# A hybrid decoder layer on eight cores: weight conversions in halves, table copies and scratch zeroing placed elsewhere

## The edit

The conversions become 96 of half the rows each, two to a branch: a new step "convert" comes after the first and the middle unit of a branch, and waits for that unit's exponential. SyncE's one wait for all conversions becomes waits for as many as the next load needs. The spreading of the bias rows moves behind the `h_dram` store of block 1, the indicators behind that of block 2. The zeroing of the halves of `QA` moves ahead of the last compression copies.

```diff
@@ slot_order, branch
             yield ("exp", g, ph, j)
+            if ti in (0, len(tiles) // 2):
+                yield ("convert", g, ph, j)
...
-        for i in range(sv.shape[0] // 128):
-            conv_jobs.append((dv[i * 128:(i + 1) * 128, :], sv[i * 128:(i + 1) * 128, :]))
+        for i in range(sv.shape[0] // 64):
+            conv_jobs.append((dv[i * 64:(i + 1) * 64, :], sv[i * 64:(i + 1) * 64, :]))
...
+    converts = [s for s in ORDER if s[0] == "convert"]
@@ sp
-        for i in range(4):
-            e.wait_ge(*conv[i].at(44 + i))
+        converted(e, 16)
...
+        converted(e, 24)        # ahead of the loads of WBF and WBN
...
+        converted(e, 32)        # ahead of WO
...
+        converted(e, 64)        # ahead of FF1
...
+            if n == 0:
+                converted(e, 96)  # ahead of FF2
...
+    def converted(e, n):
+        for i in range(4):
+            e.wait_ge(*conv[i].at(n - 4 + i))
@@ pool
-        e.dma_start(out=KS0[64:128, :], in_=D["ind"][:, :]).then_inc(*ld_ind.up(0, 16))
-        e.dma_start(out=KS1[0:64, :], in_=D["ind"][:, :]).then_inc(*ld_ind.up(1, 16))
-
-        e.wait_ge(*st_row.at("s"))
-        e.dma_start(out=ebs_w.ap()...).then_inc(*st_bc.up("w", 16))
-        e.dma_start(out=ebs_s.ap()...).then_inc(*st_bc.up("s", 16))
         for stl in range(8):
             e.wait_ge(*a_hT.at(4 * stl + 2))
             e.dma_start(out=h_dram[stl]...).then_inc(*st_h[stl % 2].up(stl, 16))
+            if stl == 1:
+                e.wait_ge(*st_row.at("s"))
+                e.dma_start(out=ebs_w.ap()...).then_inc(*st_bc.up("w", 16))
+                e.dma_start(out=ebs_s.ap()...).then_inc(*st_bc.up("s", 16))
+            if stl == 2:
+                e.dma_start(out=KS0[64:128, :], in_=D["ind"][:, :]).then_inc(*ld_ind.up(0, 16))
+                e.dma_start(out=KS1[0:64, :], in_=D["ind"][:, :]).then_inc(*ld_ind.up(1, 16))
...
-            if kind == "wg":
-                for i in range(3):
-                    n = 3 * SEQ.index(g) + i
-                    if n >= 4:
-                        e.wait_ge(*conv[n % 4].at(n - 4))
-                    dv_, sv_ = conv_jobs[n]
-                    e.dma_start(out=dv_, in_=sv_).then_inc(*conv[n % 4].up(n, 16))
+            if kind == "convert":
+                n = converts.index(s)
+                e.wait_ge(*e_ex.at(s[1:4]))
+                if n >= 4:
+                    e.wait_ge(*conv[n % 4].at(n - 4))
+                dv_, sv_ = conv_jobs[n]
+                e.dma_start(out=dv_, in_=sv_).then_inc(*conv[n % 4].up(n, 16))
@@ dve
+        v.wait_ge(*st_h[0].at(6))
+        v.wait_ge(*st_h[1].at(7))
+        v.wait_ge(*st_q.at(7))
+        for b in range(2):
+            v.memset(QA[b][64:128, 0:4, :], 0.0)
+            v.memset(QA[b][0:64, 4:8, :], 0.0)
         for g in range(2):
             v.wait_ge(*c_k2.at(g))
             v.tensor_copy(KCc[...], bank(0)[...]).then_inc(*c_kco.up(g))
...
-        v.wait_ge(*st_h[0].at(6))
-        v.wait_ge(*st_h[1].at(7))
-        v.wait_ge(*st_q.at(7))
-        for b in range(2):
-            v.memset(QA[b][64:128, 0:4, :], 0.0)
-            v.memset(QA[b][0:64, 4:8, :], 0.0)
         v.memset(ebf[:, :, :], 0.0)
         v.memset(accp, 0.0).then_inc(*e_go.up())
```

More of the change, by code:

```diff
@@ L746, in pool @@
                         in_=hTs[stl % 2].rearrange("p d (u w t) -> p d u w t", u=2, w=2)[:, :, :, 0, :]).then_inc(*st_h[stl % 2].up(stl, 16))
+            if stl == 1:
+                e.wait_ge(*st_row.at("s"))
+                e.dma_start(out=ebs_w.ap().rearrange("(h r) n -> h r n", h=8),
+                            in_=rows_dram[:, 0:1536].rearrange("h (o n) -> h o n", o=1).broadcast_to([8, 128, 1536])).then_inc(*st_bc.up("w", 16))
+                e.dma_start(out=ebs_s.ap().rearrange("(h r) n -> h r n", h=8),
+                            in_=rows_dram[:, 1536:2304].rearrange("h (o n) -> h o n", o=1).broadcast_to([8, 128, 768])).then_inc(*st_bc.up("s", 16))
+            if stl == 2:
+                e.dma_start(out=KS0[64:128, :], in_=D["ind"][:, :]).then_inc(*ld_ind.up(0, 16))
+                e.dma_start(out=KS1[0:64, :], in_=D["ind"][:, :]).then_inc(*ld_ind.up(1, 16))
             if stl == 7:
```

## The program it belongs to

```python
def reference(x, ...):                     # x: (4, 4096, 1024) float32
    h = rms_norm(x, g_attn)
    z = h @ w_in                           # projections, split into q, k, v, gates
    o_fox = fox_attention(fq, fk, fv, f_logit, b_forget)     # 8 heads, causal, decay
    o_nsa = nsa_attention(...)             # compressed + selected + window branches, relative bias
    merged = sigmoid(g_a) * (o_fox @ w_br_fox) + sigmoid(g_b) * (o_nsa @ w_br_nsa)
    x = x + merged @ w_out
    h = rms_norm(x, g_mlp)
    x = x + square(relu(h @ w_ff1)) @ w_ff2
    return rms_norm(x, g_final)
```

## Where the time went without the edit

| what | value |
|---|---|
| time, median of 3 runs | 1839.05 us (1838.74 to 1846.37) |
| the profiled execution's own time | 1850.21 us |
| its span (core 1, the slowest of 8; 1824.6 to 1848.7) | 1848.7 us |
| TensorE matmul busy | 1612.5 us, 87% |
| ScalarE, VectorE, GpSimd busy | 53%, 45%, 9% |
| x tile load (512 KB), median from issue to landing | 4.8 us |
| `ebs_w` (3072 KB), `ebs_s` (1536 KB), `ind` (512 KB each): from issue to landing | 42.8, 56.9, 49.5 us |
| conversions of `wg`, `wf` (512 KB each): median from issue to landing | 15.1, 8.4 us |
| issue of the second batch's last `wg` conversion; last conversion of all | 434.3 us; 1021.3 us |
| TensorE on an x tile (0 to 110 us), cores 0, 1, 4, 6 | 7.1, 13.2, 6.2, 8.5 us |
| core 6 (span 1824.6 us): TensorE on "issue", 372 to 1110 us | 9.5 us |

### One profiled run, no edit

One profiled execution on the slowest core, in us unless ns is written; L12 is line 12 of the kernel. 1 busy time (PEld: TensorE's weight loads), 2 busy tenths in 40 slices (PEclk: granted clock), 3 DMA queues, 4 the chain that ended last, 5 costly groups with the idle time before them and its releaser, 6 DMA issues.

```text
span 1848.7 us, 40617 instructions; the slowest of 8 cores (1824.6 to 1848.7 us)
## 1 busy us (share of the span) xinstructions
PE 1612.5 (87%) x14652; PEld 910.3 (49%) x14652; DVE 838.2 (45%) x1654; ACT 974.5 (53%) x1542; POOL 170.9 (9%) x198
## 2 busy tenths in 40 slices
PE   5799999677877888778788787999999999899897
PEld 3465665545554545455545454444444444444343
DVE  1344544366666768484848471232241350440422
ACT  3355544176878899979897885242230230330311
POOL 3000002100000000001000100222100000000000
PEclk9899999867888899989898888999999999999998
DMA  9952335853332222222222236410256265364343
GB/s 169 177 142 81 92 103 81 137 72 49 49 49 41 57 42 55 49 48 53 44 41 55 41 103 192 137 58 1 69 153 212 99 188 192 103 194 137 122 154 112
DMA packets 149028, 182.61 MB, mean 99 GB/s; under 512 B 59545, under 2 KB 115617, under 8 KB 147395
## 3 DMA queue, kind: packets, MB, share of 16 engines
q1 hardware_dynamic: 129940, 130.46, 23.7%
q0 software_dynamic: 18896, 49.56, 16.2%
HBM read 195.40 MB, written 50.89 MB: 133 GB/s over the span
## 4 chain that ended last, share of the span: by engine, by line
PE 69%; ACT 13%; issue 8%; DVE 6%; DMA 3%; SPq 1%; DVEq 0%; ACTq 0%; POOL 0%; POOLq 0%
PE pair L968 67%; ACT arena L880 10%; ACT arena L893 1%; DVE arena L1432 1%; DMA arena<-xf 1%; DMA out<-arena 1%; PE pair L977 1%; PE pair L1173 1%; DMA arena<-ohc 1%; SPq L667 1%; PE pair L1208 0%; DMA arena<-h_own 0%; ACT arena L942 0%; DVE arena L1465 0%; DVE arena L1472 0%
## 5 line engine op out<-in xcount | busy, mean ns | idle before, releaser
L968 PE MATMUL pair<-arena 128*128 128x65 bf16 (+10 forms) x13936 | 1574.5, 275 | 193.9 <-ACT arena L880 86.6
L968 PEld LDWEIGHTS pair<-arena 128*128 128x128 bf16 (+2 forms) x13936 | 862.5, 102 | 878.2 <-issue 346.7
L880 ACT ACTIVATE arena<-pair 128x1024 bf16<-128x1024 f32 x634 | 616.7, 1033 | 112.5 <-PE pair L968 108.4
L914 ACT ACTIVATE arena<-pair 128x512 f32<-128x512 f32 x128 | 76.0, 597 | 309.7 <-PE pair L968 305.9
L1432 DVE TENSOR_TENSOR arena<-arena 128x520 bf16<-128x520 bf16 x272 | 189.5, 733 | 6.6 <-PE pair L968 4.2
L1601 DVE SCALAR_TENSOR_TENSOR arena<-pair,arena 128x512 bf16<-128x512 f32 x128 | 88.0, 690 | 117.1 <-ACT arena L914 117.1
L1571 DVE TENSOR_TENSOR arena<-pair,arena 128x512 f32<-128x512 f32 x32 | 20.6, 686 | 199.8 <-PE pair L968 199.8
L1584 DVE TENSOR_TENSOR arena<-pair,arena 128x512 f32<-128x512 f32 x32 | 22.1, 692 | 118.4 <-PE pair L968 118.4
L902 ACT ACTIVATE arena<-pair 128x512 f32<-128x512 f32 x32 | 19.1, 597 | 92.1 <-PE pair L968 92.0
L1472 DVE CAST arena<-arena 128x508 bf16<-128x508 f32 (+15 forms) x32 | 14.2, 443 | 106.2 <-ACT arena L893 106.2
L1441 DVE TENSOR_TENSOR arena<-arena 128x1024 bf16<-128x1024 bf16 x90 | 58.6, 693 | 5.3 <-ACT arena L880 5.3
(11 more groups left out here) (138 smaller groups left out, 812.9 us busy)
## 6 DMA issues: line engine op xcount, KB each, us to landing
arena<-wf_bf SPq DMA_DIRECT2D x256, 128.0 KB, 3.1
arena<-wf_bf SPq DMA_DIRECT2D x128, 256.0 KB, 4.0
arena<-xf SPq DMA_DIRECT2D x32, 512.0 KB, 4.8
wf_bf<-wf POOLq DMA_DIRECT2D x32, 512.0 KB, 8.4
arena<-xo SPq DMA_DIRECT2D x16, 512.0 KB, 4.9
out<-arena SPq DMA_DIRECT2D x16, 512.0 KB, 2.8
h_own<-arena POOLq DMA_DIRECT2D x8, 512.0 KB, 6.2
q_own<-arena POOLq DMA_DIRECT2D x8, 512.0 KB, 3.1
```

The lines of the kernel that those rows point to most:

```text
L880: e.activation(Pts[n % 9], scores(u)[:, :], AF.Exp, scale=SCALE).then_inc(*e_ex.up(u))
L914: e.activation(sqr[n % 2], bank(2 + ffc % 4)[:, 0:512], AF.Square).then_inc(*g_sq.up(n))
L968: return e.matmul(o, lhsT, rhs, start=first, stop=last, skip_group_check=True)
```

## A guess before measuring

TensorE was taken to set the time, the change acting through its waits; 5 at the start, 10 in attention and 2.5 in the tail sum to about 18 us, so 1821 us, range 1804 to 1838.

## Timing with the edit

Faster: a run takes 0.84% less time than it did.

| what | before | after |
|---|---|---|
| time, median of 5 runs | 1839.05 us (1837.13 to 1846.37) | 1829.12 us (1823.53 to 1890.39) |
| ratio of the undisturbed runs, 95% interval | | 0.9916 [0.9888, 0.9943] |
| profiled execution: its own time; span of the slowest core | 1850.21; 1848.7 us | 1823.53; 1822.0 us |
| last query store issued (end of the projections), mean of 8 cores | 338.0 us | 337.5 us |
| last zeroing (release of attention), mean | 368.6 us | 365.2 us |

The means are worked out from the same answers for each of the eight cores: the starts of the last query store, of the zeroing that raises `e_go` and of the last exponential, and the sums of TensorE's waits. One run of after was disturbed (1890.39 us) and is left out of the ratio.

A forecast was written before the change was run, and what follows sets the result against it.

The forecast's parts named there:

- the start: First 110 us: without the table and indicator copies an x tile lands about 17 us earlier; half returns as waits, net 5 us.
- attention: Attention stage: TensorE's 22.6 us of issue waits, read as late instruction fetches behind conversion bursts, fall by about half: 10 us.
- the tail before it: Between last compressed tile and attention: four scratch zeroings of about 0.63 us each, moved into VectorE's idle time, give 2.5 us.
- The strongest other way: Moved tables stall x as before; doubled conversions keep every fetch wait and add some: 1845 us, no separate chance given.

## Looking back

### Why the prediction was right or wrong

The forecast was 1821 us, a gain of 18 us made of 5 at the start, 10 in attention and 2.5 in the tail before it. Measured was 1829.12 us, 0.9916 [0.9888, 0.9943] of the time before, about 15 us, inside the stated range. The direction and the main mechanism were right. Two terms were mis-sized, in opposite directions: the start gave 0.5 us where 5 were forecast, and nearly all of TensorE's waits in attention went where half were forecast.

**The main cause: TensorE no longer stands behind bursts of weight conversions.** The forecast read TensorE's waits for "issue", with no engine or transfer shown, as instructions fetched late behind three conversions issued together, called that inference, and expected half of the waits to go. Nearly all went: of 18.5 us on the mean of the cores 1.4 us were left. Attention fell from 751.0 to 736.0 us, 15 us where 10 were forecast; but the profiled execution before was a long one, and with tables and zeroing moved and the conversions as before the kernel showed 15.1 us of waits and 746.3 us of attention, which makes it 10. With the conversions' part of the change alone the kernel took 0.9935 of the time before, and with the rest alone 1.0013.

What made the waits is the number of transfers in flight together. Whole conversions of 16 KB packets, one at a branch, left 1.4 us of waits, as halves do; halves bunched with up to four in flight brought 10.2 us back and the whole time with them (0.9997); the same bunch with one in flight left 1.7 us. And three plain copies of 1 MB issued together by SyncE, added to the changed kernel in 14 groups, made 65.8 us of issue waits and 1.0379 of the time. As 30 of the 119 waits of over 1 us then began with no conversion in flight, it takes neither GpSimd nor a conversion, only bulk load on the DMA engines.

That the waits are for late instructions can be read from the trace before. In one wait of 4.13 us the DMA engines carried 32 packets of conversions and one of instructions, on a queue that brought 124 packets of 16 KB in all; no packet has the name of its engine, but TensorE has 31,910 recorded instructions, 257 for each of these packets, and no other engine has 4,000. There are 47 waits of over 1 us on the eight cores, and each ended 1.0 to 1.6 us after a packet of that queue landed. And on the six cores where all 31,910 are recorded, all 36 such waits end 187 to 189 instructions past a multiple of 256 in TensorE's own count: TensorE stops where a block of its instructions ends.

The Trainium skill says in "Runtime: NRT & Kernel Launch", section "Instruction fetch mechanics", that an engine streams its instructions in blocks of 16 KiB over its own DMA queue, and that the cost is mostly hidden. The trace agrees on the block (2.03 MB in 124 packets on that queue), and on "mostly" by count: 626 of these packets came during attention on the eight cores, and 47 waits of over 1 us. The rest is not small: 18.5 us of waits a core before, and 65.8 us with the plain copies.

The metric is the slowest core, and it gained more than the mean one. Before, the three cores with the most waits (22.6 to 24.6 us) were the slowest (1845.7 to 1848.7 us), and the two with the least (11.7 and 12.5 us) had spans of 1824.6 and 1833.3 us; after, all eight spans lie between 1816.1 and 1822.0 us. With the conversions' part alone the mean core took 1823.0 us against 1830.6 before on the same chip, 7.6 us less, and the slowest one 12 us less.

**The start: the step that failed.** The forecast took the tables from beside a load of x that had needed 21.67 us, expected that tile to land 17 us earlier and half of the gain to come back as new waits, 5 us net. The first gain came: the first block's queries were stored 12.3 us earlier (75.1 against 87.4 us on the mean of the cores). Then nearly all of it went back: the last block's queries were stored only 0.5 us earlier. The 3 MB and 1.5 MB table copies, issued at 78.4 and 79.5 us, were in flight when a tile of x was asked for at 94.34 us; it took 19.83 us, and TensorE waited 10.9 us on x tiles on the mean of the cores where it had waited 9.8. The forecast itself had read that a load there has only 8 to 20 us until it is used; a load of some 20 us overruns that, and "half" had no row behind it. The stall was moved, not removed. The Trainium skill says under "Trainium Kernel Development and Optimization", section "Key Constraints", that transfers issued from different engines run on the same 16 DMA engines and interleave. The trace agrees: the x tile, issued by SyncE, landed at 114.17 us, the 3 MB table, issued by GpSimd, at 114.1.

**The zeroing: right for its own stage.** 2.5 us were forecast. From the last query store to the release of attention it took 30.7 us before and 27.7 after on the mean of the cores, 3.0 us less. That these reach the end of the kernel is not shown: tables and zeroing together came out at 1.0013 [0.9985, 1.0042].

**The sum.** That 15 us were measured where 18 were forecast is partly luck: the start gave 0.5 us of its 5, and the waits in attention, of which nearly all went and not half, filled part of the gap.

**The strongest other way**, that twice as many conversions would keep every fetch wait and add some, came in its first half only: the moved tables did stall x as long as before, but with the number of conversions doubled and few in flight the waits went. The lesson is that count and queue depth are different things.

What stays open: the granted clock over 370 to 1100 us was 0.91 on every core after and 0.87 to 0.91 before. How much of the 15 us is the stalls themselves and how much the lower clock beside them was not separated. Nor was it whether an instruction packet is late because the bulk packets hold the DMA engines or through the DRAM that they read and write, as every burst loaded both. Nor was it tried to move the tables to a place where x is not held up.

### What to carry to other kernels

When TensorE waits for "issue" with nothing behind it, look at what bulk transfers were issued in the 20 us before. Here three conversions of 512 KB each, queued together, stood before waits of up to 6.3 us, although no engine needed their data yet; all 47 waits of over 1 us began 4 to 18 us after such an issue. Count also the engine's own instructions: that every long wait here ended at the same place in 256 told the wait for a block of instructions from any other. Keep one bulk background transfer in flight, by a wait on the one before or by spreading the issues; halving them added nothing that the runs resolve. And before moving a transfer out of the way of a load, read how much slack the loads have at the new place: a stall of 20 us moved to loads with 8 to 20 us of slack is the same stall later.

### What the runs showed of the hardware

- Background DMA traffic that no engine waits for slowed TensorE through its instruction stream: 14 bursts of three plain 1 MB copies from DRAM to DRAM added 64.4 us of issue waits (65.8 against 1.4 us), with single waits of up to 9.2 us on core 1.
- TensorE's long issue waits stand at the ends of its instruction blocks: all 36 of over 1 us on six cores before the change, and all 86 on six cores with the plain copies, ended 187 to 190 instructions past a multiple of 256.
- The depth of the queue decided, not the packet: with one conversion issued at a time the waits were 1.4 us a core, in packets of 16 KB and of 8 KB alike; with up to four halves queued (128 packets of 8 KB) they were 10.2 us, with three whole conversions (96 packets of 16 KB) 15.1 to 18.5 us.
- TensorE alone showed it to this extent: in the kernel before, on core 1, the issue waits of ScalarE and of VectorE in attention came to 0.4 and 1.0 us, beside TensorE's 22.6 us. TensorE also has the most instructions to bring, 31,910 against under 4,000 on either of them.
